# Moving the tile loads of an attention merge to ScalarE's queue, its transposes one bank earlier, and reordering the start of two spatial gating stages

### What is the reference?

```python
def spatial_gating(u, v, ln_g, ln_b, w_s, b_s):
    v = layer_norm(v, ln_g, ln_b)
    vc = v.reshape(B, S // CHUNK, CHUNK, G_A, C // G_A)
    s = jnp.einsum('gpq,bcqge->bcpge', w_s, vc) + b_s.T[:, :, None]
    return u * s.reshape(B, S, C)

def mixture_of_dilations(q, k, v):
    # three dilated window attentions, each with its output o and log-denominator l
    w = jax.nn.softmax(jnp.stack(lses, axis=0), axis=0)
    return jnp.sum(w[..., None].astype(o.dtype) * o, axis=0)

    y_a = spatial_gating(gelu(u_a), gelu(v_a), ln_g, ln_b, w_s, b_s) * silu(z_a)
    y_b = mixture_of_dilations(...) * silu(z_b)
    m = g_a * (y_a @ w_pa) + g_b * (y_b @ w_pb)
    return x + rms_norm_3(m @ w_o, g_post)
```

### What does the change do?

In the merge, the loads of tiles 0, 1 and 2 are all issued by SyncE at the start, ahead of weight block 1. The loads of tiles 3 to 7 are issued by ScalarE, ahead of the first product of the tile two before, and after the gating that frees their buffer. The transposes are placed one bank earlier. In both gating stages the bias is loaded first; VectorE makes its low part at the start, after a wait for the bias and for both affine rows, and ahead of the shift vector `less`; ScalarE computes the squares of tile t + 1 in step t ahead of `lay_base`, where it computed those of tile t + 2 behind it.

```diff
--- before.py
+++ after.py
@@ -199,9 +199,6 @@
         def _(sp):
             def load(it, j, p):
                 weights.load(sp, at, w, width, b0, it)
-                if merge:
-                    for t in merge.LOADED_AFTER.get(it, ()):
-                        merge.load(sp, t)
             if aside:
                 aside.sync(sp, True)
             if late:
@@ -3235,8 +3232,7 @@
 class Merge:
 
 
-    TURNED_AT = {5: 0, 6: 1, 8: 2, 9: 3, 11: 4, 12: 5, 14: 6, 15: 7}
-    LOADED_AFTER = {1: (1, 2), 2: (3, 4), 3: (5, 6)}
+    TURNED_AT = {4: 0, 5: 1, 7: 2, 8: 3, 10: 4, 11: 5, 13: 6, 14: 7}
     SUMMED_AT = {0: 0, 1: 1, 3: 2, 4: 3, 6: 4, 7: 5, 9: 6, 10: 7}
     GATED_AFTER = {1: (0, 1), 2: (2, 3, 4), 3: (5, 6, 7)}
 
@@ -3252,8 +3248,6 @@
     def load(self, eng, t):
 
         p, d = t % 3, self.core.d
-        if t >= 3:
-            eng.wait_ge(self.sig("gated"), t - 2)
         for i in range(3):
             eng.dma_start(self.o[p][:, i, :, :], d["att3"][i, :, t * P:(t + 1) * P, :].rearrange("h t e -> t h e")
                           ).then_inc(self.sig(f"loaded{p}"), 16)
@@ -3263,8 +3257,9 @@
 
         if first:
             self.load(sp, 0)
+            self.load(sp, 1)
+            self.load(sp, 2)
         else:
-            self.load(sp, NT - 1)
             for p in range(2):
                 sp.wait_ge(self.sig(f"stored{p}"), 16 * (NT // 2))
 
@@ -3361,6 +3356,9 @@
 
         t, act = 2 * it + b // 2, self.core.nc.scalar.activation
         p, q = t % 3, (t + 1) % 3
+        if t >= 1 and t + 2 < NT:
+            a.wait_ge(self.sig("gated"), t)
+            self.load(a, t + 2)
         a.wait_ge(self.sig("shares"), t + 1)
         if t >= 3:
             a.wait_ge(self.sig("turned"), t - 2)
@@ -3495,8 +3493,8 @@
                         sp.wait_ge(sig("done"), t)
                     sp.dma_start(uz[t % 3][:, :, :], d["uz"][mine, ds(t * P, P)].rearrange("(k p) t -> p k t", p=P)
                                  ).then_inc(sig(f"gates{t % 3}"), 16)
+                sp.dma_start(bs, d["b_spatial"][0:1, gs, :].rearrange("o g t -> o (g t)")).then_inc(sig("bias_in"), 16)
                 load_rows(0, 0, 0)
-                sp.dma_start(bs, d["b_spatial"][0:1, gs, :].rearrange("o g t -> o (g t)")).then_inc(sig("bias_in"), 16)
                 for to, of in ((g, d["sgu_g"][:, mine]), (b_, d["sgu_b"][:, mine])):
                     sp.dma_start(to, of).then_inc(sig("affine_in"), 16)
                 sp.dma_start(ws[:, :, :], d["w_spatial"][:, gs, :]).then_inc(sig("spatial_in"), 16)
@@ -3545,13 +3543,11 @@
                 ins.then_inc(sig("base"), 1)
                 a.wait_ge(sig("base"), 1)
                 lay_base(0, 0)
-                if half == 0:
-                    squares(1, 1, 0)
                 for t in range(NT):
+                    if half == 0 and t + 1 < NT:
+                        squares(t + 1, (t + 1) % 2, (t + 1) // 2)
                     if t + 1 < NT:
                         lay_base(t + 1, (t + 1) % 2)
-                    if half == 0 and t + 2 < NT:
-                        squares(t + 2, t % 2, t // 2 + 1)
                     rounds(t, t % 2)
 
             @block.gpsimd
@@ -3566,6 +3562,9 @@
             def _(v):
                 v.sem_inc(sig("done"), 2)
                 v.sem_inc(sig("split"), 2)
+                v.wait_ge(sig("bias_high"), 1)
+                v.wait_ge(sig("affine_in"), 32)
+                nc.vector.tensor_tensor(bias[1][:, :], bs, bias[0][:, :].bitcast(F32), ALU.subtract).then_inc(sig("bias_low"), 1)
                 if half == 0:
                     nc.vector.tensor_reduce(less[:, :], sums[:, :, :], AX.X, ALU.add).then_inc(sig("less"), 1)
                     v.wait_ge(sig("less"), 1)
@@ -3596,9 +3595,6 @@
                                                       uz[t % 3][:, 4 * q:4 * q + 4, :].rearrange("p k t -> p (k t)"), ALU.mult)
                     ins.then_inc(sig("done"), 1)
 
-                v.wait_ge(sig("bias_high"), 1)
-                nc.vector.tensor_tensor(bias[1][:, :], bs, bias[0][:, :].bitcast(F32), ALU.subtract).then_inc(sig("bias_low"), 1)
-                v.wait_ge(sig("affine_in"), 32)
                 norm(0, 0, 0)
 
                 def body(t, p, j):
```

### Where does the old version spend its time?

One profiled execution on the slowest core, in us unless ns is written; L12 is line 12 of the kernel. 1 busy time (PEld: TensorE's weight loads), 2 busy tenths in 40 slices (PEclk: granted clock), 3 DMA queues, 4 the chain that ended last, 5 costly groups with the idle time before them and its releaser, 6 DMA issues. The chain is left out here.

```text
span 4918.5 us, 55757 instructions
## 1 busy us (share of the span) xinstructions
PE 4309.8 (88%) x21602; PEld 3524.4 (72%) x21602; DVE 1857.1 (38%) x3257; ACT 1335.8 (27%) x2341; POOL 1091.1 (22%) x544
## 2 busy tenths in 40 slices
PE   8997888869993888569999999999899999967897
PEld 6886766757771877547788887888688888856775
DVE  3031565661475665224244234000033333346432
ACT  3120322342213444312000003111144444443121
POOL 2220001241231665212122212211111111122220
PEclk9997998969996999889999999999999999978898
DMA  3233102221323110211111112232243334266322
GB/s 119 101 141 82 32 17 48 75 92 38 123 105 135 37 39 18 77 55 35 52 52 35 59 45 67 103 130 82 98 102 90 98 100 110 68 207 185 137 83 80
DMA packets 277876, 412.07 MB, mean 84 GB/s; under 512 B 52853, under 2 KB 187894, under 8 KB 272122
## 3 DMA queue, kind: packets, MB, share of 16 engines
q1 hardware_dynamic: 222330, 308.97, 20.6%
q10 hardware_dynamic: 53104, 94.92, 5.2%
q0 software_dynamic: 2192, 4.80, 0.4%
HBM read 285.66 MB, written 122.95 MB: 83 GB/s over the span
## 5 line engine op out<-in xcount | busy, mean ns | idle before, releaser
L136 POOL TENSOR_TENSOR weights_wlow<-weights_raw,weights_whigh 128x1024 fp32r<-128x1024 f32 (+1 forms) x236 | 668.7, 2855 | 2559.2 <-ACT weights_whigh L127 2559.2
L263 PE MATMUL acc<-h_high_half,weights_whigh 128*128 128x512 f32 x1440 | 566.0, 393 | 81.6 <-POOL weights_wlow L136 69.8
L127 ACT ACTIVATE weights_whigh<-weights_raw 128x1024 fp32r<-128x1024 f32 (+1 forms) x236 | 267.4, 1163 | 1279.2 <-PE acc L263 654.9
L263 PE MATMUL acc<-h_high_half,weights_wlow 128*128 128x512 f32 x1440 | 564.3, 392 | 0.0
L263 PE MATMUL acc<-h_low_half,weights_whigh 128*128 128x512 f32 x1440 | 564.3, 392 | 0.0
L263 PEld LDWEIGHTS acc<-h_high_half,weights_whigh 128*128 128x128 f32 x1440 | 273.2, 190 | 143.4 <-POOL weights_wlow L136 71.4
L3161 PE MATMUL acc<-h_high_half,weights_whigh 128*128 128x512 f32 x768 | 332.3, 433 | 0.0
L263 PEld LDWEIGHTS acc<-h_low_half,weights_whigh 128*128 128x128 f32 x1440 | 272.7, 189 | 57.2
L263 PEld LDWEIGHTS acc<-h_high_half,weights_wlow 128*128 128x128 f32 x1440 | 273.2, 190 | 56.5
L266 PE MATMUL acc<-weights_whigh,h_high_half 128*128 128x512 f32 x768 | 300.6, 391 | 13.9 <-PEq L189 13.9
L3161 PE MATMUL acc<-h_low_half,weights_whigh 128*128 128x512 f32 x768 | 302.8, 394 | 0.0
(11 more groups left out here) (526 smaller groups left out, 8091.9 us busy)
## 6 DMA issues: line engine op xcount, KB each, us to landing
weights_raw<-w_cols SPq DMA_DIRECT2D x94, 512.0 KB, 5.0
weights_raw<-w_ff SPq DMA_DIRECT2D x64, 512.0 KB, 3.8
weights_raw<-w_rows SPq DMA_DIRECT2D x30, 1024.0 KB, 7.3
att<-gated_result_sb SPq DMA_DIRECT2D x96, 130.0 KB, 2.2
merge_o_sb<-att SPq DMA_DIRECT2D x24, 520.0 KB, 6.6
weights_raw<-w_out SPq DMA_DIRECT2D x24, 512.0 KB, 3.8
cols<-cols1p_out ACTq DMA_DIRECT2D x40, 256.0 KB, 2.0
rows<-rows1p_out ACTq DMA_DIRECT2D x32, 256.0 KB, 2.6
```

The source lines that it names most:

```text
L127: self.core.nc.scalar.activation(high[p][:, half * (KC // 2):(half + 1) * (KC // 2), :], raw[half], ACT.Copy).then_inc(self.core.sem("roun ...
L136: self.core.nc.gpsimd.tensor_tensor(low[p][:, hs, :], raw[half], high[p][:, hs, :].bitcast(F32), ALU.subtract).then_inc(self.core.sem("wei ...
L263: mm = nc.tensor.matmul(core.acc[b][:, :], wt[p][:, k, c * P:(c + 1) * P], h[:, k, half * HALF:(half + 1) * HALF], start=first, stop=final)
```

### What were the times without the change?

| | before |
|---|---|
| median of 3 runs | 4920.15 us (4919.66 to 4930.24) |
| the profiled execution | 4920.15 us, span 4918.5 us |
| PE / DVE / ACT / POOL busy | 88% / 38% / 27% / 22% |
| first gating stage, merge with proj_a0, second gating stage | about 4332 to 4396, 4398 to 4528, 4528 to 4589 us |
| stretch 4400 to 4440 us | DMA engines busy 0.97, 281 GB/s |

### Did it help?

Run time went up by 0.64%.

| | before | after |
|---|---|---|
| median, both kernels on the same chip | 4919.9 us (4 runs) | 4954.5 us (4 runs, 4945.4 to 4957.0) |
| ratio after / before | | 1.0064, 95% interval 1.0051 to 1.0078 |
| span of the profiled execution | 4918.5 us | 4947.4 us |
| first gating stage | 66.3 us | 66.8 us |
| merge with proj_a0 | 130.0 us | 151.9 us |

A forecast was written before the change was run, and what follows sets the result against it. The prediction took the merge to be bound by the tile-by-tile chain of VectorE shares, ScalarE first product and VectorE sums, not by TensorE. Its terms, 9 + 8 + 3 + 5 = +25 us, gave 4945 us, range 4930 to 4958.

The forecast's parts named there:

- What bounds the stage: Merge: TensorE does not set the end; the tile-by-tile chain of VectorE shares, ScalarE first product and VectorE sums does.
- The late weight block: Start of the merge: block 1 behind three tiles puts tile 0's sums at about 4429 instead of 4419.01 us, about +9 us.
- The loads on ScalarE: Merge, tiles 1 to 5: ScalarE waits for gating, then issues loads before products; 2.5 us for each of three tiles, about +8 us.
- The earlier transposes: Merge: transposes one bank earlier wait for gating, before ScalarE rounds the last block; about +3 us, twice at most.
- The gating stages: Both gating stages: low bias waits for both affine rows, shift vector releases squares late; about +2.5 us each, +5 us.
- The rival: Merge: ScalarE's queue takes loads in under 1.5 us a tile, block 1 arrives soon enough; 4915 us, chance 0.04 faster.

### Why was the prediction right?

The prediction was 4945 us with a range of 4930 to 4958, 25 us above the median before; 4954.5 us were measured, a ratio of 1.0064 (1.0051 to 1.0078), and 1.0053 (1.0040 to 1.0067) when both were timed again. The main cause is that ScalarE starts the first products of the merge late: tile 0's product stands behind the rounding of a weight block that now arrives behind three tiles, and later products stand behind loads that ScalarE now issues itself. With weight block 1 issued ahead of tiles 1 and 2 again and the later loads back on SyncE, the merge took 130.5 us instead of 151.9 us (130.0 us before the change), and the kernel stood at 1.0011 (1.0002 to 1.0020). Of these 21.4 us, 1.4 us is an early tile 0 in that one execution; about 20 us is the cause's. Below, a step is the time from the end of one tile's sums on VectorE to the end of the next tile's.

- **What bounds the stage.** The prediction said that TensorE follows a chain from tile to tile through VectorE and ScalarE. That holds: with the transposes put back TensorE's 40.0 us of waits for gating became 36.6 us of waits for emptied banks, and the stage became only 1.8 us shorter.
- **The late weight block, foreseen at +9 us.** Tile 0's sums ended 9.9 us later (34.8 instead of 24.9 us after the first matmul): they started 9.1 us later and took 0.9 us longer. The block came behind three tiles on SyncE's queue; 7.25 MB took about 25 us, where 27 us had been worked out, and ScalarE waited 15.06 us for it with tile 0's product behind. With the block alone issued early again the merge took 142.6 us, 9.3 us less. The prediction did not say that tile 0's sums had been held by tile 1's rows before, with a wait of 8.71 us; that wait did end 4.1 us sooner, but as the prediction said, it gained nothing behind the late block. The longer sums, 5.30 instead of 4.42 us, were not foreseen; GpSimd's two weight splits of block 1 ran at that time (4430.14 to 4434.8 us, the sums from 4433.69 us), and with the block early again the sums took 4.42 us. The Trainium skill, page "SBUF — State Buffer", section "Who interferes with whom", says that a VectorE instruction with two SBUF inputs contends with a GpSimd instruction that reads SBUF; the trace agrees, with these 0.9 us.
- **The loads on ScalarE, foreseen at +8 us.** Steps to tiles 1, 3 and 4 grew from 10.4 us to 13.4, 14.6 and 13.4 us, 10.2 us in all, and moving only these loads back took 10.2 us from the stage. The prediction counted 2.5 us for each of the three, though the starts it gave, 6.5 instead of 3.5 us after the sums, differ by 3 us, and 3.0 us is what two of the steps show. It is the issue of 3.9 us less the 0.9 us by which GpSimd's gating was over before the shares were ready. It was right that tiles 2 and 5 would hide their loads: their steps are 14.6 us in both kernels, as two small additions of VectorE take 4.2 us longer there beside GpSimd's weight split. At tile 3, where ScalarE issues tile 5's loads, the issue took 3.30 + 1.75 us instead of 3.9 us. Tile 5's loads had been slow on SyncE too, 3.04 + 1.73 us; why is open.
- **The earlier transposes, foreseen at +3 us, 6 us at most.** They cost about 2 us: putting them back took 1.8 us from the stage. They matter where the prediction placed them, at the last rounding of a weight block. It waits for the bank that now stands behind tile 5's transposes, and tile 6's product stands behind the rounding. The step to tile 6 was 19.2 to 20.1 us in the five profiles with the early transposes and 17.8 to 18.1 us in the three without.
- **The gating stages, foreseen at +5 us, 2.5 us in each. This step missed.** They cost 0.5 and 0.3 us in the profile of the changed kernel, 1.0 and 0.3 us on average over seven profiles. With their change alone the kernel was at 1.0003 (0.9994 to 1.0013). In the first stage the starts were late as said: VectorE's first scaling came 10.9 us after the stage's start instead of 8.8 us, and ScalarE's squares of tile 0 at 10.9 instead of 5.3 us. Of the 2.1 us on VectorE 2.1 us were left at tile 6 and 1.1 us at the last tile. In the second stage the first scaling was only 0.8 us later (9.1 instead of 8.3 us), and the last one 0.7 us. So the delay of the first tile was taken as too large, above all in the second stage. VectorE's waits for rows fell from 9.5 to 1.9 us with these stages changed alone, and those for ScalarE's roots rose from 7.7 to 15.3 us; that the first made up for the second is not shown.

The parts foreseen were 9, 8, 3 and 5 us; the profiles show 9.9, 10.2, about 2 and 0.8 us. The sum of the stages is 22.7 us in the first profile and 24.1 us in the second, near the 25 us forecast, and that closeness is partly luck, as parts that were too high and too low nearly balanced. The first comparison gave more, 31 us (25 to 38 by the interval), the second 26 us (20 to 33). The profiled execution of before also reached the first gating stage 4.6 to 6.9 us earlier than those of the other kernels, even the one that measured no difference, with the same program up to there. It took 4920.15 us, 4 us less than the later medians of this kernel (4924.4 us), which points to the spread of single executions and not to an effect of the change; a second profile of it is not on record.

The rival, that ScalarE's queue takes the loads in under 1.5 us a tile and the block is there in time, failed on both conditions: 3.8 to 5.1 us a tile, and a block that arrived 25 us after the stage began. No run tried weight block 1 between tiles 1 and 2, which might keep tile 1's earlier arrival without the late block.

### What carries over to other kernels?

Before a load is moved up, look at what is issued behind it, who waits for that, and what stands behind the waiter in its own program order. Here tile 1's earlier rows ended one wait of tile 0's sums 4.1 us sooner, and the weight block that had been pushed back put a longer one in its place. A DMA issue on a compute engine costs its issue time (3.9 us for 2 MB in four transfers) wherever the engine is on the chain. A wait ahead of it decides whether that time can be hidden: ScalarE was idle from 4433.7 us on, but had to wait for GpSimd's gating until 4441.45 us, and of the issue that began only then 3 us stuck out. It is free where the chain already waits for something longer, as for tiles 2 and 5 here. A late first tile is worth no more than what is left of it at the last tile, so compare the starts at both ends of the stretch before the delay is added to a sum.

### What did the runs show of the hardware?

Moving a load between two issuing queues changed the cost of its issue little: the three loads of 520 KB and one of 512 KB of a tile took 3.8 to 5.1 us of ScalarE's time in the changed kernel and 3.7 to 4.8 us of SyncE's in the kernel before (tiles 3 to 6; tile 3 alone 2.29 + 1.60 us and 2.28 + 2.02 us). VectorE's additions on 128x8 elements took 2.24 and 2.30 us instead of 0.17 us while GpSimd's weight splits ran:

```profile
4454.75 4.68 POOL L136 TENSOR_TENSOR weights_wlow<-weights_raw,weights_whigh 128x1024 fp32r<-128x1024 f32 x2
```

```profile
4454.89 2.24 DVE L3297 TENSOR_TENSOR merge_den_sb<-merge_ws_sb 128x8 f32<-128x8 f32 x1
4457.16 2.30 DVE L3298 TENSOR_TENSOR merge_den_sb<-merge_den_sb,merge_ws_sb 128x8 f32<-128x8 f32 x1
4459.49 0.20 DVE L3299 RECIPROCAL merge_den_sb<-merge_den_sb 128x8 f32<-128x8 f32 x1
```

The first fence is the timeline of POOL in the changed kernel, the second that of DVE. Each addition ends with one of the two splits, and the reciprocal, with one input, comes right behind. These 4.2 us are what hid the loads of tiles 2 and 5.
